# A two-layer hybrid decoder trunk: rows 0 to 63 and rows 64 to 127 of TensorE take turns in the products of 64 rows

## The chip, the cores and the metric

The kernel runs on one core of a Trainium2 chip. The metric is the device time of one execution in microseconds (us); lower is better. TensorE is called PE, its weight loads PEld, VectorE DVE, ScalarE ACT, GpSimd POOL; SP is the engine that issues the weight transfers.

## What is computed

Two layers, each a mixer and a feed-forward part, over 256 tokens of width 1024, all in f32. The mixer has an RWKV-7 branch with 8 heads of 64 and a gated DeltaNet branch with 4 heads of 128. The places that matter here are in the RWKV-7 branch:

```python
w_log = -jax.nn.softplus(-(w0 + jnp.tanh(wl) @ w_decay_up).astype(f32)) - 0.5
decay = jnp.exp(-jnp.exp(w_log))
a = jax.nn.sigmoid((a0 + al @ w_iclr_up).astype(f32))
...
def step(S, inp):
    r_t, w_t, k_t, v_t, a_t, b_t = inp
    sa = jnp.einsum('bhvk,bhk->bhv', S, a_t)
    S = S * w_t[:, :, None, :] + sa[..., None] * b_t[:, :, None, :] + v_t[..., None] * k_t[:, :, None, :]
    return S, jnp.einsum('bhvk,bhk->bhv', S, r_t)
```

Here `wl` and `al` have 64 columns each, so `wl @ w_decay_up` and `al @ w_iclr_up` (the low-rank products) contract over 64 rows. The kernel computes the recurrence in blocks of 128 tokens; for this it needs, for each head and block, the products of two key-like matrices (b and k, scaled by the decays) with two query-like ones (a and r, scaled likewise), which contract over the 64 entries of a head. The feed-forward part is a dense SwiGLU in layer 0 and the two best of 8 SwiGLU experts in layer 1.

## The kernel before

The program is written out engine by engine; each engine runs its own queue in program order, and semaphores tie the queues together. Weights come in slabs of 1 MB. SP issues the transfers, ACT makes a rounded high part of each slab (L1123, L1131, L1368), DVE the rest (`less_high`, L1468), and PE multiplies both with the activations. All PE matmuls go through the helper `mm` at L526, all transposes through L530. One f32 product is two PE instructions in the trace, each a weight load and a matmul.

A layer's mixer has these stages on PE: `project(L)` (23 slabs of w_in, with small products in between), `turn_tokens(L)` (transposes), `groups(L)` (the recurrences) and `finish_mixer(L)`.

Within `project`, the low-rank products stand between slabs 8 and 9. `lora_up` holds `w_decay_up` in rows 0 to 63 and `w_iclr_up` in rows 64 to 127; `LO` holds tanh(wl) and al in the same rows. Each half has NT = 4 products of 64 x 128 weights with 256 columns, first all four of rows 0 to 63 into PSUM banks 4 and 5, then all four of rows 64 to 127 into banks 6 and 7. `lora_done` counts the finished halves. ACT waits for it twice (sigmoids of the decays, then of the rates, L1171 and L1175).

`groups(L)` has three pairs of groups. In pairs 0 and 1 a group g = 2 * pair + s (s = 0, 1) is two RWKV heads, one (hh = 0) in rows 0 to 63 and one (hh = 1) in rows 64 to 127. In pair 2 it is two DeltaNet heads of 128 rows, whose order does not change. For each group there are 8 key-query products: 2 heads x 2 blocks c of tokens x 2 matrices (`BH`, `KH`), each with 256 columns (`AR`, its two matrices side by side). They stand in the order hh, c, matrix, so rows 0 to 63 have four products (eight instructions) in a row, and then rows 64 to 127. The group uses four of PSUM's eight banks, 4 s to 4 s + 3: hh of `BH` in bank 4 s + hh, of `KH` in bank 4 s + 2 + hh. The last product of the group raises `mat_done[s]`.

DVE waits for `mat_done[s]`, masks `BH`'s part (`masked`, L1660), cuts the diagonal blocks out (L1667), masks `KH`'s part (L1660), and does the same for s = 1. PE goes on with transposes of what L1667 made, s = 0 and then s = 1, and then with the products that invert the triangular matrices. There PE, DVE and ACT (copies out of PSUM, L1246) take turns until the group pair is done. In pair 0 PE waits ahead of the key-query products for ACT's copies of transposed tokens (L1233).

Of the kernel before, what the change touches and what calls it, by code (L numbers as in the profile page):

```python
# [28 lines left out]
P = 128  # L29
D = 1024  # L30
T = 256
# [3 lines left out]
NT = RW // P  # L35
# [84 lines left out]
def trunk(nc, x, norm1_g, w_in, tshift_mu, w0, w_decay_up, a0, w_iclr_up, w_gate_up, k_k, k_a, r_k, lnx_g, lnx_b,  # L120
          w_pa, conv_w, a_log, dt_bias, gdn_norm_g, w_pb, w_out, norm2_g, ffn_w_gate, ffn_w_up, ffn_w_down,
          moe_router, moe_w_gate, moe_w_up, moe_w_down, final_g, out, dbg=None):
    with ExitStack() as ctx:
# [6 lines left out]
        ps = ctx.enter_context(nc.psum_tensor("ps", [P, 8, 512], F32))  # L130
# [34 lines left out]
        def view(off, n, rows=P):  # L165
            return arena[0:rows, off:off + n]
# [22 lines left out]
        AR = view(o_AR, 2048).rearrange("p (q s n) -> p q s n", q=8, s=2)  # L189
        BH = view(o_BH, 1024).rearrange("p (q n) -> p q n", q=8)  # L190
        KH = view(o_KH, 1024).rearrange("p (q n) -> p q n", q=8)
# [6 lines left out]
        Q1, K1, V1 = view(o_QKV, 1024), view(o_QKV + 1024, 1024), view(o_QKV + 2048, 1024)  # L198
        KBQ = view(o_KBQ, 2048).rearrange("p (q s n) -> p q s n", q=8, s=2)
# [125 lines left out]
        lora_acted, lora_done = sem("lora_acted"), sem("lora_done")  # L325
# [43 lines left out]
        for phase, n, ring in ((("mix", 0), N_MIX, MIX_RING), (("ffn", 0), N_FFN, FFN_RING),  # L369
                               (("mix", 1), N_MIX, MIX_RING), (("moe", 1), N_FFN, FFN_RING)):  # L370
            for i in range(n):

                slot, s = i % ring, first[phase] + i
# [150 lines left out]
        def _(pe):  # L524
            def mm(out, lhsT, rhs, start=True, stop=True, **kw):
                return nc.tensor.matmul(out, lhsT, rhs, start=start, stop=stop, **kw)  # L526
# [67 lines left out]
            def project(L):  # L594
                norm(2 * L)
                pe.wait_ge(small_in[L], 64)
                pe.wait_ge(consts_made, 2)
                for o in range(9):
                    in_slab(L, o)

                pe.wait_ge(lora_acted, 2 * (L + 1))
                for lo, bank in ((0, 4), (64, 6)):
                    for t in range(NT):
                        last = mm(ps[:, bank + t // 2, (t % 2) * T:(t % 2 + 1) * T],
                                  lora_up[lo:lo + 64, t * P:(t + 1) * P], LO[lo:lo + 64, 0:T])
                    last.then_inc(lora_done, 1)
                in_slab(L, 9)
                in_slab(L, 10)
                pe.wait_ge(kk_squared, L + 1)
                pe.wait_ge(decay_sig, L + 1)  # L610
                token_sums(SQ, 4, 2).then_inc(kk_summed, 1)
                in_slab(L, 11)
                in_slab(L, 12)
                pe.wait_ge(rate_sig, L + 1)
                for t in range(NT):
                    last = mm(ps[:, 6 + t // 2, (t % 2) * T:(t % 2 + 1) * T],
                              gate_up[:, t * P:(t + 1) * P], LO[:, T:2 * T])
                last.then_inc(lora_done, 1)
                pe.wait_ge(kk_inverted, L + 1)
                spread_roots(SQ, (4, 5)).then_inc(kk_spread, 1)  # L620
                in_slab(L, 13)
                in_slab(L, 14)
                pe.wait_ge(kk_used, L + 1)
                pe.wait_ge(ab_split, 2 * (L + 1))
                for i in range(2):
                    for k in range(KT):
                        last = split_mm(ps[0:GH, 4, i * T:(i + 1) * T], w_ab_high[:, k, i * GH:(i + 1) * GH],
                                        w_ab_low[:, k, i * GH:(i + 1) * GH], mix_norm_high[:, k, :],
                                        mix_norm_low[:, k, :], k == 0, k == KT - 1)
                last.then_inc(ab_done, 1)  # L630
                for o in range(15, 17):
                    in_slab(L, o)
                pe.wait_ge(rk_ready, L + 1)
                pe.wait_ge(gate_kept, L + 1)
                head_sums(head_ones, SQ, 6).then_inc(rk_summed, 1)
                in_slab(L, 17)
                pe.wait_ge(qk_squared, 2 * L + 1)
                pe.wait_ge(ab_act, 3 * L + 3)
                pe.wait_ge(ab_dve, 3 * L + 1)
                token_sums(QSQ, 4, 1).then_inc(qk_summed, 1)  # L640
                in_slab(L, 18)
                pe.wait_ge(qk_squared, 2 * L + 2)
                pe.wait_ge(bonus_made, L + 1)
                token_sums(KSQ.rearrange("p q n -> p (q n)"), 6, 1).then_inc(qk_summed, 1)
                in_slab(L, 19)
                pe.wait_ge(qk_inverted, 2 * L + 1)
                spread_roots(q_root, (4, 5)).then_inc(qk_spread, 1)
                pe.wait_ge(qk_inverted, 2 * L + 2)
                spread_roots(k_root, (6, 7)).then_inc(qk_spread, 1)
                in_slab(L, 20)  # L650
                in_slab(L, 21)

                pe.wait_ge(qk_used, 2 * L + 2)
                pe.wait_ge(ab_dve, 3 * L + 3)
                for h in range(GH):
                    last = mm(ps[:, 4 + h, :], sel[:, h, :], GB)
                last.then_inc(spread, 1)
                in_slab(L, 22)

                pe.wait_ge(spread_kept, L + 1)  # L660
                for c in range(2):
                    last = mm(ps[:, 4, c * GH:(c + 1) * GH], GB[:, c * P:(c + 1) * P], ident[0:GH, 0:GH])
                last.then_inc(cols_turned, 1)
# [21 lines left out]
            def groups(L):  # L685

                for pair in range(3):
                    rw = pair < 2
# [30 lines left out]
                    for s in range(2):  # L719
                        g = 2 * pair + s  # L720
                        if pair:
                            pbase = sbase - (len(R_SUMS))
                            pe.wait_ge(mat_summed[s], pbase + RS_AT["o"])
                        elif s == 1:
                            pe.wait_ge(gdn_kept, L + 1)
                            pe.wait_ge(gdn_keyed, L + 1)
                            pe.wait_ge(cols_kept, L + 1)
                        if pair == 2 and s == 0:
                            pe.wait_ge(gdn_ready, L + 1)
                        for q in range(4):  # L730
                            hh, c = q // 2, q % 2
                            dst = ps[:, 4 * s + q // 2, (q % 2) * T:(q % 2 + 1) * T]
                            if rw:
                                r = slice(64 * hh, 64 * hh + 64)
                                last = mm(dst, BH[r, 2 * g + c, :], AR[r, 2 * g + c, :, :])
                                last = mm(ps[:, 4 * s + 2 + q // 2, (q % 2) * T:(q % 2 + 1) * T],
                                          KH[r, 2 * g + c, :], AR[r, 2 * g + c, :, :])
                            else:
                                h = 2 * (g - 4) + hh
                                last = mm(dst, K1[:, h * T + c * P:h * T + (c + 1) * P], KBQ[:, 2 * h + c, :, :])  # L740
                        last.then_inc(mat_done[s], 1)
                    for s in range(2):
                        summed_(s, "d")
                        for q in range(4):
                            last = turn(ps[:, 4 * s, q * P:(q + 1) * P], DG[s][:, q, 0:P])
# [5 lines left out]
                    if not rw:  # L751

                        for i in range(2):
                            last = mm(ps[:, 4 * i, :], head_ones[:], KK[:, i * 512:(i + 1) * 512])
# [15 lines left out]
                    for s in range(2):  # L770
                        summed_(s, "last1")
                        for q in range(4):
                            last = turn(ps[:, 4 * s, q * P:(q + 1) * P], DG[s][:, q, P:2 * P])
# [39 lines left out]
                    if rw:  # L813
                        for s in range(2):
                            for hh, cols, rows, n in heads(s):
                                last = mm(ps[:, 4 * s + 2 * hh, 0:n], MK[s][:, 2 * hh, 0:P], TV[:, 0, cols])
# [8 lines left out]
                    for s in range(2):  # L825
                        copied(s, "u0")
                        for hh, cols, rows, n in heads(s):
                            if rw:
                                dst = ps[rows, 4 * s + 2, 0:n]
                                mm(dst, TB[:, cols], UB[s][:, 2 * hh, 0:n], True, False)  # L830
                                last = mm(dst, TK[:, cols], TV[:, 0, cols], False, True)
                            else:
                                last = mm(ps[:, 4 * s + 2, hh * P:(hh + 1) * P], TKN[:, cols], UB[s][:, 2 * hh, :])
# [3 lines left out]
                    for s in range(2):  # L837
                        g = 2 * pair + s
                        copied(s, "s")
                        for hh, cols, rows, n in heads(s):  # L840

                            dst = ps[:, 4 * s + 2 * hh, 0:n] if rw else ps[:, 4 * s, hh * P:hh * P + n]
                            if rw:
                                mm(dst, AR[rows, 2 * g + 1, 0, :], SB[s][rows, 0, 0:n], True, False)
                                last = mm(dst, MK[s][:, 2 * hh + 1, 0:P], TV[:, 1, cols], False, True)
                            else:
                                last = mm(dst, KG[:, cols], SB[s][:, hh, :])
# [7 lines left out]
                    for s in range(2):  # L855
                        g = 2 * pair + s
                        copied(s, "u1")
                        for hh, cols, rows, n in heads(s):
                            for c in range(2):
                                q = 2 * hh + c  # L860
                                dst = ps[rows, 4 * s + 3, c * P:(c + 1) * P] if rw else \
# [4 lines left out]
                                if c == 1:  # L866
                                    if rw:
                                        last = mm(dst, SB[s][rows, 0, 0:n], AR[rows, 2 * g + 1, 1, :], False, True)
                                    else:
                                        last = mm(dst, SB[s][:, hh, :], QG[:, cols], False, True)  # L870
# [1080 lines left out]
```

## Time and profile before

| | us |
|---|---|
| median of 3 timed runs | 1928.33 (1927.53 to 1935.66) |
| span of the profiled execution | 1924.5 |
| PE busy in it | 1826.8 (95%) |
| PE weight loads busy | 1717.5 (89%) |
| DVE busy | 1225.6 (64%) |
| ACT busy | 1040.8 (54%) |

The span runs from the first to the last instruction of the profiled execution; the timed runs hold what lies around it too. PE busy means that at least one matmul is in flight, not that the array is full. A row of the time-ordered view merges equal instructions that follow each other: start, length of the whole, engine, line, operation, tiles, shape, count, and in brackets the engine's idle time before it and who ended that. An idle time "<-issue" was ended by nothing that the profile shows. The granted clock (PEclk) is a share of 2.4 GHz.

### The profile page before, as it was taken

The page shows a single profiled execution, that of the slowest core. Times are in us where ns is not written, and L with a number is a line of the kernel's source. Part 1 is how long each engine was busy: PE and PEld are TensorE (multiplying, and loading weights), DVE is VectorE, ACT ScalarE, POOL GpSimd, SP SyncE. Part 2 cuts the span into 40 slices and gives each one's busy share as a digit, 9 for nine tenths or more (in the row PEclk, how much of TensorE's full clock was granted, in tenths as well). Part 3 has the DMA queues.
Part 4 walks back from the last instruction along what each step waited for, and adds up shares of the span by engine and source line. Part 5 has one row for each costly group of instructions (what it writes and reads, how often), then busy time and mean ns, then how long its engine had stood idle before and what let it go on. Part 6 is the DMA issues. An engine that isn't in the chain of part 4 may idle for free.

```text
span 1924.5 us, 32295 instructions
## 1 busy us (share of the span) xinstructions
PE 1826.8 (95%) x13480; PEld 1717.5 (89%) x13480; DVE 1225.6 (64%) x1116; ACT 1040.8 (54%) x1039; POOL 22.5 (1%) x57
## 2 busy tenths in 40 slices
PE   6999999979999899899988899999999999999997
PEld 6999888979999899898888798989899998989896
DVE  4774433555443577333463687878787888878785
ACT  4564422434432556333332677767677767767674
POOL 3000000000000000000000000000000000000000
PEclk7999998999999899999997899999999999999998
DMA  5543000158550453300026798989999998989890
GB/s 167 176 125 128 23 1 1 37 178 289 186 187 23 125 161 116 103 1 1 1 88 215 254 359 300 362 295 361 311 345 335 322 362 295 361 296 360 298 361 23
DMA packets 295147, 381.60 MB, mean 198 GB/s; under 512 B 6449, under 2 KB 264678, under 8 KB 295062
## 3 DMA queue, kind: packets, MB, share of 16 engines
q1 hardware_dynamic: 293776, 378.56, 58.8%
q0 software_dynamic: 1104, 1.73, 0.3%
q8 instruction: 68, 1.11, 0.2%
q14 instruction: 17, 0.14, 0.0%
q10 hardware_dynamic: 182, 0.06, 0.0%
HBM read 379.27 MB, written 1.05 MB: 198 GB/s over the span
## 4 chain that ended last, share of the span: by engine, by line
PE 88%; DVE 5%; ACT 3%; DMA 2%; issue 1%; POOL 0%; ACTq 0%; DVEq 0%; POOLq 0%
PE ps L526 87%; PE ps L530 2%; DMA arena<-in_w_out_dram 1%; DVE arena L1660 1%; DVE low L1468 1%; ACT high L1368 1%; DMA arena<-in_w_in_dram 1%; DVE mix_low L1468 0%; ACT L1368 0%; DVE arena L1667 0%; DVE hT L1485 0%; DMA head_raw<-in_dt_bias_dram 0%; DVE arena L1699 0%; ACT mix_high L1123 0%; ACT fin_high L1131 0%
## 5 line engine op out<-in xcount | busy, mean ns | idle before, releaser
L1468 DVE TENSOR_TENSOR low<-arena,high 128x2048 fp32r<-128x2048 f32 x297 | 679.9, 2292 | 186.5 <-ACT high L1368 107.5
L1368 ACT ACTIVATE high<-arena 128x2048 fp32r<-128x2048 f32 x264 | 505.2, 1917 | 134.4 <-PE ps L526 134.3
L526 PE MATMUL ps<-high,XS_high 128*128 128x256 f32 x1408 | 407.6, 289 | 14.0 <-DVE low L1468 14.0
L526 PE MATMUL ps<-low,XS_high 128*128 128x256 f32 x1408 | 399.2, 284 | 0.0
L526 PE MATMUL ps<-high,XS_low 128*128 128x256 f32 x1408 | 399.1, 283 | 0.0
L526 PE MATMUL ps<-arena 128*128 128x128 f32 (+8 forms) x2264 | 319.8, 307 | 7.7 <-ACT arena L1233 4.0
L526 PEld LDWEIGHTS ps<-arena 128*128 128x128 f32 (+3 forms) x2264 | 280.2, 196 | 39.9 <-issue 21.7
L526 PEld LDWEIGHTS ps<-high,XS_high 128*128 128x128 f32 x1408 | 270.3, 192 | 25.4 <-DVE low L1468 18.5
L526 PEld LDWEIGHTS ps<-low,XS_high 128*128 128x128 f32 x1408 | 270.9, 192 | 2.8
L526 PEld LDWEIGHTS ps<-high,XS_low 128*128 128x128 f32 x1408 | 270.6, 192 | 0.0
L526 PE MATMUL ps<-mix_norm_high,mix_high 128*128 128x256 f32 x736 | 213.4, 290 | 4.9 <-DVE mix_norm_low L1468 4.9
L526 PE MATMUL ps<-mix_norm_low,mix_high 128*128 128x256 f32 x736 | 211.6, 287 | 0.0
L1246 ACT ACTIVATE arena<-ps 128x512 f32<-128x512 f32 (+2 forms) x188 | 94.3, 528 | 214.0 <-PE ps L526 128.9
L526 PE MATMUL ps<-mix_norm_high,mix_low 128*128 128x256 f32 x608 | 174.6, 287 | 0.0
L526 PEld LDWEIGHTS ps<-mix_norm_high,mix_high 128*128 128x128 f32 x736 | 143.2, 195 | 8.5 <-issue 8.4
L1468 DVE TENSOR_TENSOR mix_low<-arena,mix_high 128x2048 fp32r<-128x2048 f32 x44 | 100.5, 2289 | 69.1 <-ACT mix_high L1123 62.7
L526 PEld LDWEIGHTS ps<-mix_norm_low,mix_high 128*128 128x128 f32 x736 | 143.0, 194 | 0.5 <-issue 0.5
L526 PE MATMUL ps<-high,FH_high 128*128 128x512 f32 x352 | 139.0, 395 | 0.0
L526 PE MATMUL ps<-low,FH_high 128*128 128x512 f32 x352 | 138.0, 392 | 0.0
L526 PE MATMUL ps<-high,FH_low 128*128 128x512 f32 x352 | 137.1, 389 | 0.0
L526 PEld LDWEIGHTS ps<-mix_norm_high,mix_low 128*128 128x128 f32 x608 | 119.7, 197 | 0.0
L1699 DVE TENSOR_TENSOR arena<-ps,arena 128x512 f32<-128x512 f32 x72 | 49.8, 692 | 97.9 <-PE ps L526 97.8
(330 smaller groups left out, 2791.0 us busy)
## 6 DMA issues: line engine op xcount, KB each, us to landing
arena<-in_moe_w_gate_dram SPq DMA_DIRECT2D x88, 1024.0 KB, 5.4
arena<-in_moe_w_up_dram SPq DMA_DIRECT2D x88, 1024.0 KB, 5.7
arena<-in_moe_w_down_dram SPq DMA_DIRECT2D x88, 1024.0 KB, 5.3
arena<-in_w_in_dram SPq DMA_DIRECT2D x46, 1024.0 KB, 5.2
arena<-in_ffn_w_gate_dram SPq DMA_DIRECT2D x11, 1024.0 KB, 6.3
arena<-in_ffn_w_up_dram SPq DMA_DIRECT2D x11, 1024.0 KB, 5.5
arena<-in_ffn_w_down_dram SPq DMA_DIRECT2D x11, 1024.0 KB, 4.9
arena<-in_w_out_dram SPq DMA_DIRECT2D x8, 1024.0 KB, 5.1
```

What stands on the lines that cost most here:

```text
L526: return nc.tensor.matmul(out, lhsT, rhs, start=start, stop=stop, **kw)
L530: return nc.tensor.transpose(out, src, ident[0:n, 0:n])
L1246: run(dst, src, ACT.Copy).then_inc(mat_copied[s], 1)
L1368: run(high[i % HIGHS], slab(slot), ACT.Copy).then_inc(slab_high, 1)
L1468: return tt(dst, src, high_part.bitcast(F32), ALU.subtract)
L1660: return tt(dst, src, mask, ALU.mult)
L1699: tt(Gm, ps[:, 4 * s + 3, :].rearrange("p (q n) -> p q n", q=4), Gm, ALU.add).then_inc(mat_summed[s], 1)
```

## The change

Two loops are reordered. In the low-rank products the loop over the halves goes inside the loop over t; each half's last product still raises `lora_done`. In the key-query products of the RWKV heads the loop over the two heads goes innermost, so that products of rows 0 to 63 and of rows 64 to 127 stand alternately. The products, their operands and their PSUM places are the same, as are the semaphores and the branch for the 128-row heads.

```diff
-                for lo, bank in ((0, 4), (64, 6)):
-                    for t in range(NT):
+                for t in range(NT):
+                    for lo, bank in ((0, 4), (64, 6)):
                         last = mm(ps[:, bank + t // 2, (t % 2) * T:(t % 2 + 1) * T],
                                   lora_up[lo:lo + 64, t * P:(t + 1) * P], LO[lo:lo + 64, 0:T])
-                    last.then_inc(lora_done, 1)
+                        if t == NT - 1:
+                            last.then_inc(lora_done, 1)
...
-                        for q in range(4):
-                            hh, c = q // 2, q % 2
-                            dst = ps[:, 4 * s + q // 2, (q % 2) * T:(q % 2 + 1) * T]
-                            if rw:
-                                r = slice(64 * hh, 64 * hh + 64)
-                                last = mm(dst, BH[r, 2 * g + c, :], AR[r, 2 * g + c, :, :])
-                                last = mm(ps[:, 4 * s + 2 + q // 2, (q % 2) * T:(q % 2 + 1) * T],
-                                          KH[r, 2 * g + c, :], AR[r, 2 * g + c, :, :])
-                            else:
+                        if rw:
+                            for c in range(2):
+                                for bank, w in ((0, BH), (2, KH)):
+                                    for hh in range(2):
+                                        r = slice(64 * hh, 64 * hh + 64)
+                                        last = mm(ps[:, 4 * s + bank + hh, c * T:(c + 1) * T],
+                                                  w[r, 2 * g + c, :], AR[r, 2 * g + c, :, :])
+                        else:
+                            for q in range(4):
+                                hh, c = q // 2, q % 2
                                 h = 2 * (g - 4) + hh
-                                last = mm(dst, K1[:, h * T + c * P:h * T + (c + 1) * P], KBQ[:, 2 * h + c, :, :])
+                                last = mm(ps[:, 4 * s + q // 2, (q % 2) * T:(q % 2 + 1) * T],
+                                          K1[:, h * T + c * P:h * T + (c + 1) * P], KBQ[:, 2 * h + c, :, :])
                         last.then_inc(mat_done[s], 1)
```

## Rows read from the trace of the kernel before

**Rows 1.** The page's head: span, busy time and share, the chain by engine.
```profile
span 1924.5 us, 32295 instructions
...
PE 1826.8 (95%) x13480; PEld 1717.5 (89%) x13480; DVE 1225.6 (64%) x1116; ACT 1040.8 (54%) x1039; POOL 22.5 (1%) x57
...
PE 88%; DVE 5%; ACT 3%; DMA 2%; issue 1%; POOL 0%; ACTq 0%; DVEq 0%; POOLq 0%
```
**Rows 2.** Chain that ended last, in order of time: start us, us, what.
```profile
28.67 128.29 PE ps L526 x1036
156.97 5.76 DMA arena<-in_w_in_dram
...
167.16 25.93 PE ps L526 x168
...
199.06 4.08 PE ps L526 x19
...
203.17 1.24 DVE arena L1660
...
208.16 1.12 PE ps L530 x4
...
241.49 17.22 PE ps L526 x107
...
258.73 1.24 DVE arena L1660
...
807.31 4.66 PE ps L526 x19
...
812.00 1.24 DVE arena L1660
```
**Rows 3.** Timeline of PE, the gate's low-rank products, 128 rows, layer 0.
```profile
109.95 1.89 PE L526 MATMUL ps<-arena,gate_up 128*128 128x256 f32 x8
```
**Rows 4.** Timelines of layer 0's low-rank stage: all, two stretches of loads, two instants, ACT.
```profile
82.31 2.96 PE L526 MATMUL ps<-arena,lora_up 64*128 64x256 f32 x16
...
82.31 0.94 PEld L526 LDWEIGHTS ps<-arena,lora_up 64*128 64x128 f32 x5
...
83.28 0.94 PEld L526 LDWEIGHTS ps<-arena,lora_up 64*128 64x128 f32 x8
...
82.63 0.38 PE L526 MATMUL ps<-arena,lora_up 64*128 64x256 f32 x1
...
83.28 0.59 PE L526 MATMUL ps<-arena,lora_up 64*128 64x256 f32 x3
...
84.95 1.57 ACT L1171 ACTIVATE arena<-ps,vec 128x256 f32<-128x256 f32 x4
```
**Rows 5.** Busy time by stretch: from:to, length, engines' busy us (count), PEclk, DMA, GB/s.
```profile
199.06:200.75 1.69, 1.69 (x11) 1.57 (x12) 0.00 (x0) 0.87 (x1) 0.00 (x0) 1.00 0.00 0
200.80:203.17 2.37, 2.37 (x14) 2.09 (x11) 0.00 (x1) 0.00 (x0) 0.00 (x0) 0.50 0.00 0
255.72:258.73 3.01, 3.01 (x23) 2.77 (x23) 0.43 (x2) 0.00 (x0) 0.00 (x0) 1.00 0.00 0
807.31:808.30 0.99, 0.99 (x6) 0.87 (x7) 0.00 (x0) 0.86 (x1) 0.00 (x0) 1.00 0.00 0
808.40:811.70 3.30, 3.30 (x17) 3.01 (x16) 0.00 (x0) 0.00 (x0) 0.00 (x0) 0.50 0.00 0
```
**Rows 6.** Timeline behind layer 0's second key-query stage: DVE's masks, PE's return.
```profile
260.60 2.35 DVE L1660 TENSOR_TENSOR arena<-ps,later 128x1024 f32<-128x1024 f32 x2
...
263.73 0.66 PE L530 MATMUL ps<-ident,arena 128*128 128x128 f32 x4 [2.34 <-DVE arena L1667]
```
**Rows 7.** Timeline: idle time at the start and the end of key-query stages.
```profile
199.06 6.55 PE L526 MATMUL ps<-arena 64*128 64x256 f32 x32 [2.02 <-ACT arena L1233]
...
205.54 0.42 PEld L530 LDWEIGHTS ps<-ident,arena 128*128 128x128 f32 x4 [0.33 <-issue]
...
255.72 4.51 PEld L526 LDWEIGHTS ps<-arena 64*128 64x128 f32 x32 [0.17 <-issue]
```

## The prediction

> **What bounds the kernel now.** I read the page's head first: TensorE (PE) is busy 95% of the span and holds 88% of the chain that ended last [rows 1]. So time leaves only where PE gets through its own queue sooner, or where PE waits for someone who in turn waits for it. Then I read that chain in order of time around the edited places. The low-rank products lie inside a long piece that is all PE, 28.67 to 156.96, which hands over to a w_in transfer that PE itself releases [rows 2]. The key-query products are links of the chain in both layers: PE from 199.06, VectorE (DVE) at 203.17, PE again at 208.16; PE to 258.71, DVE at 258.73, PE at 263.73; in layer 1 PE from 807.31 and DVE from 812.00 [rows 2, 6]. Only the first part (s = 0) of each key-query stage is a link: DVE starts on it, does s = 0 and then s = 1, five DVE operations in all, and 4.99 us after its start PE goes on. The second part (s = 1) runs under these and is not late.
>
> Next I asked how fast the narrow products run. An f32 product is two instructions in the trace, each a weight load and a matmul. With all 128 rows, eight of the same width (gate_up, 256 columns) take 1.89 us [rows 3], and one lasts 0.38 us (by its mean), so they follow each other at (1.89 - 0.38) / 7 = 0.216 us. At that pace the 16 narrow ones of the low-rank stage would take 0.38 + 15 x 0.216 = 3.6 us; they took 2.96 [rows 4]. The reason stands in the weight loads. 
>
> **The low-rank products.** Nothing is added or removed: 16 instructions per layer in another order. The second half begins 0.97 us after the first now. Afterwards it begins as soon as its weights are in. No row shows two halves begun together; where both run, the loads follow each other at some 0.94 / 8 = 0.12 us [rows 4], about half a step of 0.216, so I bound the lag by half a step and a whole one, 0.11 to 0.22 us. Gain 0.97 - 0.22 = 0.75 to 0.97 - 0.11 = 0.86, and I take the middle, 0.81 per layer, **1.6 us** for two. It is on the path: behind it PE has no wait until 167.16 in layer 0, and that wait hangs on a w_in transfer that begins when a piece of PE's work ends [rows 2]; layer 1 has the same piece. If ScalarE, DVE or that transfer held their old times instead, the gain would be 0, which is the lower bound. The first signal of this stage (decay rates) moves from the eighth instruction issued to the fifteenth, but those of rows 0 to 63 end when they did before. The eighth of them starts at 0.32 + 6 x 0.216 = 1.62 us, 83.93, and ScalarE takes its result up only at 84.95 [rows 4], after its own work. So about 0.6 us cover the move (with 0.42 us from a start to its reader, below); without the cover the signal would come one instruction of the other half later, 0.22 us at most.
>
> **Key-query products, second pair of heads' groups (pair = 1).** The granted clock is 1.00, and DVE starts 3.01 us after PE; the stretch from 255.72 to 258.73 runs from the one to the other, and layer 1 has a second one like it [rows 5]. The model above gives the last start at 0.97 + 0.32 + 6 x 0.216 = 2.59 us (0.32: first to second matmul of a half, 82.31 to 82.63 [rows 4]), and 0.42 us from there to DVE. The change takes away the same 0.75 to 0.86. DVE starts at 3.01 - 0.81 = 2.20 us. Gain 0.81 per layer, **1.6 us** for two. What is late next: DVE wants s = 1 after three operations on s = 0, from 258.73 to about 261.8 (260.60 and half of 2.35) or 3.1 us [rows 6]; its 16 instructions need 8 x 0.216 = 1.7 us, or 3.4 at half the clock. So s = 1 stays covered at full clock and would cost up to 0.3 us at half.
>
> **Key-query products, first pair (pair = 0).** PE stood 2.02 us ahead of it in layer 0 [rows 7], and the granted clock falls from 1.00 to 0.50 (2.4 to 1.2 GHz) within the stage: at 200.77 in layer 0 and at 808.35 in layer 1, between the stretches shown [rows 5]. DVE starts after 4.11 and 4.69 us [rows 2]. The new order needs 2.20 us of full clock. Layer 0: 1.71 us at full, the other 0.49 at half, 1.71 + 0.98 = 2.69, gain 4.11 - 2.69 = 1.42; the same sum for the old order gives 1.71 + 2 x 1.30 = 4.31 where 4.11 was measured, so like against like it is 1.62; I take 1.5. Layer 1: 1.04 + 2 x 1.16 = 3.36, gain 4.69 - 3.36 = 1.3. Together **2.8 us**. Bounds: with the clock at 1.00 both stages need 2.20, gain 1.9 + 2.5 = 4.4; with the clock at 0.50 throughout both need 4.4, gain -0.3 + 0.3 = 0.
>
> TensorEngine Tiling in the Trainium skill (section Key Properties) says that a change of tiling mode drains the array, while another tile of the same mode does not. The trace agrees on the first: where the shape changes, PE stands 0.17 and 0.33 us [rows 7]. On the second it agrees too, as the other half began at 83.28 with three of the first half's still to come [rows 4].
>
> TensorE: Matmul & The Clock Gate in the Trainium skill (Part 3, span model) puts some 4 ns between the starts of matmuls in different row groups. By that the lag would be nearly 0, each of the six stages would give 0.16 us more, and the time would be 1.0 us lower. No row here shows it.
>
> **Sum.** 1.6 + 1.6 + 2.8 = 6.0 us off a span of 1924.5 [rows 1]. The median of the timed runs, 1928.33, is 3.8 us above that span; I leave that as it is: 1928.3 - 6.0 = **1922.3 us**.
>
> **Rivals.**
> 1. The low-rank gain is hidden (DVE or the transfers hold their times). For it: the chain does pass a w_in transfer at 156.97 [rows 2]. Against it: PE has no wait before, and PE's own work releases that transfer. 6.0 - 1.6 = 4.4 us, 1923.9.
> 2. The clock eats part of it. PE ends its products sooner and still waits 2.34 us for DVE [rows 6], so its idle share grows. A further 3.4 us at 0.50, as in layer 1's stage, costs 1.7 us; one or two of them, 1924 to 1925.7. Against it: the idle time itself hardly grows.
> 3. The clock helps: pair 0 falls into full clock in both layers (4.4 instead of 2.8) and one or two more slow stretches vanish, 1.7 each: 6.0 + 1.6 + 1.7 to 3.4, 9.3 to 11.0 us, 1917.3 to 1919.
> 4. It does not do what it says: the halves pair up no better than now because the look-ahead isn't what limits them. Gain 0, 1928.3. Against it: loads go from five to eight per 0.94 us as soon as both halves are in sight [rows 4].
> 5. Slower: every switch of half drains the array. Then nothing overlaps: at pair 1 DVE starts at 0.32 + 14 x 0.216 + 0.42 = 3.76 us, plus seven switches at 0.17 (the cheaper stand at a change of shape [rows 7]) = 4.95, that is +1.94; the same for the low-rank stage (3.34 + 1.19 against 2.59), and 1.5 times that, 2.9, at pair 0 (4.11 and 4.69 against 3.01 now). 2 x (1.94 + 2.9 + 1.94) = 13.6, 1941.9. With c per switch it is 5.2 + 49 c (5.2 from 3.76 - 3.01 and 3.34 - 2.59, counted alike; 49 is seven switches times 1 + 1.5 + 1 in two layers), so it passes 9.6 us (0.5%) from c = 0.09 us on. Against it: the first half's last products were not held up when the second began [rows 4].
>
> **How the numbers follow.** Forecast 0.63 (1920.5 with all upper bounds, 1.7 + 1.7 + 4.4 = 7.8 us, to 1926.8 with the least of pair 1 alone, 1.5), rival 1 0.10, rival 2 0.08, rival 3 0.10, rival 4 0.05, rival 5 0.04. The range takes in the forecast's own, rivals 1 and 2 and the nearer part of rival 3, and leaves out the rest: 1918.5 to 1927.5. A measurement of this kernel tells about 0.5%, 9.6 us, from no change. Below 1918.7 lies most of rival 3: faster 0.09; slower is rival 5: 0.04; same 0.87.
>
> **What would show it.** In the changed kernel's profile the 16 low-rank instructions should take about 2.1 to 2.2 us instead of 2.96, weight loads should come at the faster pace from the start, and DVE should start 2.1 to 2.3 us after PE at pair 1, with five operations and 4.99 us to PE's return unchanged. At pair 0 it should be 2.2 to 3.4 us by the clock. Loads still in two paces, or stands of 0.1 us and more between products, would prove me wrong on the mechanism; a wait of PE at 167 that is longer by what the low-rank stage saved would prove me wrong on the path.

## The result, and the profile after

The changed kernel takes 1919.04 us (median of 7 runs, 1916.07 to 1919.88) against 1928.33 (7 runs, 1923.56 to 1935.66): ratio 0.9946, interval 0.9931 to 0.9962. That is 9.3 us by the medians and 10.4 by the ratio, where 6.0 were forecast. The time lies within the range, but the ratio is just beyond the 0.5% (9.6 us) that I had set as the least that can be told from no change, and "same" had 0.87 of my chances. The interval reaches to both sides of that limit. The profiled execution's span fell from 1924.5 to 1914.0, by 10.5 us.

The mechanism first. The low-rank stage of layer 0 in the timeline of the changed kernel (all of it, the loads of two stretches, one instant on TensorE, the first product of the next slab, ScalarE), to be read against [rows 4]:

```profile
82.26 0.95 PEld L526 LDWEIGHTS ps<-arena,lora_up 64*128 64x128 f32 x10
...
83.23 0.63 PEld L526 LDWEIGHTS ps<-arena,lora_up 64*128 64x128 f32 x6
...
82.26 0.49 PE L526 MATMUL ps<-arena,lora_up 64*128 64x256 f32 x2
...
84.19 0.39 PE L526 MATMUL ps<-mix_norm_high,mix_high 128*128 128x256 f32 x1
...
84.90 1.57 ACT L1174 ACTIVATE arena<-ps,vec 128x256 f32<-128x256 f32 x4
```

Ten loads stand where five stood, and the instant just after the start already shows two matmuls in flight: their starts lie 0.01 us apart, for the whole stage. In the kernel before, the next slab's first product stands here:

```profile
85.21 0.39 PE L526 MATMUL ps<-mix_norm_high,mix_high 128*128 128x256 f32 x1
```

From the stage's start to that product it was 85.21 - 82.31 = 2.90 us and is 84.19 - 82.26 = 1.93. That is **0.97 us**, the whole of the old lag; I had expected 0.81. ScalarE takes the first signal up at 84.90, still after its own work.

The chain of the changed kernel in order of time (start, us, what), to be read against [rows 2], and the busy time by stretch of the four key-query stages, from TensorE's start to VectorE's, against [rows 5]:

```profile
28.81 127.13 PE ps L526 x1036
...
166.39 24.50 PE ps L526 x168
...
196.86 3.67 PE ps L526 x16
...
200.56 1.24 DVE arena L1663
...
205.56 0.66 PE ps L530 x4
...
237.53 16.30 PE ps L526 x104
...
253.85 1.24 DVE arena L1663
```
```profile
197.05:200.38 3.33, 3.33 (x18) 2.70 (x19) 0.00 (x0) 0.68 (x1) 0.00 (x0) 0.50 0.00 0
251.80:253.85 2.05, 2.05 (x19) 1.85 (x20) 0.43 (x2) 0.00 (x0) 0.00 (x0) 1.00 0.00 0
799.93:801.15 1.22, 1.22 (x12) 1.11 (x14) 0.00 (x0) 0.87 (x1) 0.00 (x0) 1.00 0.00 0
801.25:802.57 1.32, 1.32 (x10) 1.08 (x8) 0.00 (x1) 0.00 (x0) 0.00 (x0) 0.50 0.00 0
852.44:854.49 2.05, 2.05 (x20) 1.85 (x21) 0.43 (x2) 0.00 (x0) 0.00 (x0) 1.00 0.00 0
```

At pair 1 VectorE starts after 2.05 us instead of 3.01, in both layers: 0.96 us. At pair 0 it is 200.56 - 196.86 = 3.70 instead of 4.11 (the clock was low from the start this time) and 802.57 - 799.93 = 2.64 instead of 4.69. From VectorE's start to TensorE's return it is 205.56 - 200.56 = 5.00 us, as before. So the six stages give 2 x 0.97 + 2 x 0.96 + 0.41 + 2.05 = **6.3 us** in this pair of executions. The other 4.2 of the 10.5 us lie between the stages. Worked out from the starts of the stages in both traces:

| start of | before | after | difference | gained in the stages up to there | the rest, so far |
|---|---|---|---|---|---|
| low-rank, layer 0 | 82.31 | 82.26 | -0.05 | 0 | -0.05 |
| pair 0, layer 0 | 199.06 | 196.86 | -2.20 | 0.97 | -1.23 |
| pair 1, layer 0 | 255.72 | 251.80 | -3.92 | 1.38 | -2.54 |
| low-rank, layer 1 | 692.73 | 686.12 | -6.61 | 2.34 | -4.27 |
| pair 0, layer 1 | 807.31 | 799.93 | -7.38 | 3.31 | -4.07 |
| pair 1, layer 1 | 863.24 | 852.44 | -10.80 | 5.36 | -5.44 |
| end | 1924.5 | 1914.0 | -10.5 | 6.32 | -4.2 |

The work between the stages is the same, instruction for instruction. What differs is the granted clock. By the clock records of the two traces, 133.1 us behind the first low-rank stage are at 0.50 before and 126.3 after, and 5.8 of these 6.8 us lie outside the key-query stages. Where TensorE works it loses half of such time, so this makes up to 2.9 of the 4.2 us (an estimate); the rest is not accounted for. Busy time by stretch, first of the kernel before, from the low-rank stage to pair 0 and from pair 0 to pair 1 of layer 0 (length, busy time of PE, PEld, DVE, ACT and POOL, then PEclk):

```profile
82.30:199.00 116.70, 113.60 (x885) 106.95 (x884) 70.18 (x91) 67.27 (x77) 2.54 (x4) 0.97 0.42 132
199.06:255.70 56.64, 54.31 (x400) 49.91 (x400) 20.55 (x26) 17.18 (x35) 0.00 (x0) 0.88 0.00 1
...
183.80:190.40 6.60, 6.60 (x29) 6.01 (x29) 2.36 (x2) 2.05 (x2) 0.00 (x0) 0.50 0.19 72
```

and the same of the changed kernel:

```profile
82.20:196.80 114.60, 111.25 (x886) 104.97 (x884) 70.13 (x91) 67.27 (x77) 2.55 (x4) 0.99 0.43 134
196.86:251.80 54.94, 51.95 (x400) 47.23 (x400) 20.54 (x26) 17.18 (x35) 0.00 (x0) 0.91 0.00 1
...
183.50:186.70 3.20, 3.20 (x15) 3.20 (x16) 1.00 (x1) 2.05 (x2) 0.00 (x0) 0.50 0.25 98
186.90:190.40 3.50, 3.50 (x32) 3.50 (x31) 1.16 (x2) 0.00 (x0) 0.00 (x0) 1.00 0.00 0
```

Where the old kernel ran from 183.8 to 190.4 at 0.50 with TensorE busy throughout, the new one has 1.00 again from 186.9 on, and 0.99 instead of 0.97 over the stretch. Whether the change brings that, or another execution of the same program would have had it too, these two traces can't tell.

### The profile page after: what moved, and what is told of

The parts are those of the page before. It is cut to its first block, busy times and chain, and to the rows that moved or that the text cites. A ratio compares the mean times of both kernels' runs of the same rounds, so it can differ in the third digit from the quotient of the medians.

```text
span 1914.0 us, 32295 instructions
## 1 busy us (share of the span) xinstructions
PE 1816.5 (95%) x13480; PEld 1707.4 (89%) x13480; DVE 1225.5 (64%) x1116; ACT 1040.8 (54%) x1039; POOL 22.6 (1%) x57
## 4 chain that ended last, share of the span: by engine, by line
PE 88%; DVE 5%; ACT 3%; DMA 2%; issue 1%; POOL 0%; ACTq 0%; DVEq 0%; POOLq 0%
PE ps L526 87%; PE ps L530 2%; DMA arena<-in_w_out_dram 1%; DVE arena L1663 1%; DVE low L1471 1%; ACT high L1371 1%; DMA arena<-in_w_in_dram 1%; DVE mix_low L1471 0%; ACT L1371 0%; DVE arena L1670 0%; DVE hT L1488 0%; DMA head_raw<-in_dt_bias_dram 0%; DVE arena L1702 0%; ACT mix_high L1126 0%; ACT fin_high L1134 0%
## 5 line engine op out<-in xcount | busy, mean ns | idle before, releaser
L526 PE MATMUL ps<-arena 128*128 128x128 f32 (+8 forms) x2264 | 313.2, 306 | 7.7 <-ACT arena L1236 4.0
L526 PEld LDWEIGHTS ps<-arena 128*128 128x128 f32 (+3 forms) x2264 | 273.4, 195 | 40.3 <-issue 21.7
```

## The experiments

**Theory A**: the halves run side by side as far as TensorE's look-ahead reaches; the six stages give what the traces show, and the rest is where the granted clock happened to fall, which differs from run to run. **Theory B**: the rest follows steadily from the change, because the work behind it moves to another place or meets fewer stretches at half clock. **Theory C**: the low-rank gain is lost on the way to pair 0.

### One part at a time, and the change once more

e1: only the first hunk of the diff, put into the kernel before.

> The kernel before with the low-rank products alone in the new order. The changed kernel's trace shows this stage 0.97 us shorter per layer, on PE's path. Theory A (the six stages give 6.3 us, and the other 4 us of the result come from where the granted clock happened to fall and differ from run to run): 1.9 us faster than before, within about 3 us by the clock. Theory B (the rest is a steady follow-on of this stage, since all behind it moves to another place): 4 to 6 us faster. Theory C (slabs and VectorE hold their times): no gain.

Measured: 1924.51 us (12 runs) against 1929.22 (35 runs), ratio 0.9975 (0.9960 to 0.9989), so 2.1 to 7.7 us. The stage is 0.97 us shorter in both layers. Theory C falls. By the interval the time gained is just above the 1.9 us of the two stages; the medians lie 4.7 us apart, which is what Theory B expected and still within the 3 us that Theory A left to the clock.

e2: only the second hunk.

> The kernel before with the key-query products alone in the new order. Theory A: the four stages give 0.96 + 0.96 at full clock and 0.4 + 2.1 in the profiled pair, 4.4 us, and at full clock throughout 3.8; so 4 to 4.5 us faster, within about 3 us by the clock. Theory B (a steady follow-on of these stages through fewer stretches at half clock): 8 us faster or more.

Measured: 1923.05 us (12 runs), ratio 0.9966 (0.9952 to 0.9980), 3.9 to 9.3 us. VectorE starts after 2.05 us at pair 1, twice, and after 2.05 and 2.96 at pair 0. The interval holds the stages' own 4.7 (0.96 x 2 and 2.8, below) and Theory B's 8, so it decides nothing between the two.

e4: the change once more, with the same runs of before.

> The changed kernel once more, against the kernel before on this chip. Theory A: the six stages give the same steps again (0.97 at full clock, more at half), but the stretches at half clock lie elsewhere and the profiled rest of 4 us comes out as another number; the ratio lies between 0.994 and 0.997. Theory B: the rest is again near 4 us and the ratio again 0.994 to 0.995.

Measured: 1918.91 us (12 runs), ratio 0.9950 (0.9933 to 0.9966). The result stands, and the two parts add up within their errors (4.8 + 6.6 by their ratios, 9.6 together). This execution found all four key-query stages at full clock:

```profile
197.28:199.32 2.04, 2.04 (x18) 1.85 (x20) 0.00 (x0) 0.86 (x1) 0.00 (x0) 1.00 0.00 0
252.34:254.39 2.05, 2.05 (x19) 1.85 (x20) 0.43 (x2) 0.00 (x0) 0.00 (x0) 1.00 0.00 0
804.91:806.96 2.05, 2.04 (x18) 1.85 (x20) 0.00 (x0) 0.87 (x1) 0.00 (x0) 1.00 0.00 0
859.98:862.02 2.04, 2.04 (x19) 1.85 (x20) 0.42 (x1) 0.00 (x0) 0.00 (x0) 1.00 0.00 0
```

Against [rows 5] its stages gave 8.6 us, and yet its span is 1921.9, 2.6 us below 1924.5. The rest came out as +6.0 us here and -4.2 us in the first pair: in single executions it is no constant, as Theory A says. Behind the first low-rank stage this trace has 142.7 us at 0.50, against 126.3 in the first trace of the same program. But the 12 runs still lie 10.3 us below the kernel before by the medians and 9.6 by the ratio. What differs from run to run should cancel there, so Theory A leaves some 3 us unexplained; as the interval begins at 6.6 us, about what the stages give, a steady part as in Theory B is not shown either.

### A coarser alternation

e3: the changed kernel with blocks of two products in the key-query stages, and an uneven order in the low-rank stage.

```diff
-                for t in range(NT):
-                    for lo, bank in ((0, 4), (64, 6)):
+                for lo, bank, t in ((0, 4, 0), (0, 4, 1), (0, 4, 2), (64, 6, 0),
+                                    (0, 4, 3), (64, 6, 1), (64, 6, 2), (64, 6, 3)):
...
-                                for bank, w in ((0, BH), (2, KH)):
-                                    for hh in range(2):
+                                for hh in range(2):
+                                    for bank, w in ((0, BH), (2, KH)):
```

> The changed kernel with a coarser alternation: key-query products in blocks of two products (four instructions) of a half, and the low-rank products as three of the first half, one of the second, one of the first, three of the second. Look-ahead theory (PE reaches four instruction pairs past the one that runs): in the key-query stages the second half still begins within 0.02 us of the first and the 32 instructions' starts still span 3.35 us at full clock; in the low-rank stage the second half begins with the first's third instruction, at 0.54 us, and the last start is at 0.54 + 0.32 + 6 x 0.216 = 2.16 us (1.62 in the changed kernel, 2.59 before). Rival (what counts is that a half's product stands right behind the other's): the key-query stages fall back by about half, to some 4 us. Time: 1.1 us above the changed kernel by the look-ahead theory.

Its timeline, low-rank stage of layer 0 (all; the loads of the first half alone; the loads from where the second half joins), then the chain at pair 1 of layer 0, where TensorE began at 253.39:

```profile
82.11 2.53 PE L526 MATMUL ps<-arena,lora_up 64*128 64x256 f32 x16
...
82.11 0.51 PEld L526 LDWEIGHTS ps<-arena,lora_up 64*128 64x128 f32 x3
...
82.64 1.38 PEld L526 LDWEIGHTS ps<-arena,lora_up 64*128 64x128 f32 x12
...
253.39 3.43 PEld L526 LDWEIGHTS ps<-arena 64*128 64x128 f32 x32 [0.17 <-issue]
```
```profile
255.53 1.24 DVE arena L1662
```

The second half joins with the first one's third instruction, at 82.64 - 82.11 = 0.53 us (0.54 expected), and the whole takes 2.53 us: a last start at 2.16, as worked out, and the 0.38 of one matmul. In the key-query stage the halves begin together although four instructions of one stand ahead of the other; VectorE starts after 255.53 - 253.39 = 2.14 us, 0.09 behind the finest alternation. So it is the look-ahead that counts, some four instruction pairs past the one that runs, and not the strict turn; the rival falls. The kernel before fits this too: there the other half's first instruction is the ninth, and it began with the fifth. The time was 1921.25 us (10 runs), ratio 0.9959 (0.9942 to 0.9976), between the parts and the whole: 2.3 us above the changed kernel by the medians, where 1.1 was expected, but the intervals of the two overlap.

### The same program twice

e5: the kernel before, unchanged.

> The kernel before, unchanged, timed against itself. Every theory expects a ratio of 1.000 within 0.0015. Its profile is a second look at the old order: the low-rank stage and pair 1 as before (last starts at 2.59 and 4.54 us), while Theory A expects other stretches at half clock, and a span that differs from 1924.5 by some us with no change in the program; Theory B (the rest of 4 us is steady) expects the same stretches within the same stages and a span within 1 us.

Measured: ratio 0.9997 (0.9984 to 1.0010). Its span is 1924.9, within 0.4 us of the first, as Theory B expected and Theory A did not, but the stretches are not the same, as Theory A expected (from the low-rank stage to pair 0 and from pair 0 to pair 1, layer 0; then from pair 0 to pair 1, layer 1):

```profile
82.40:197.50 115.10, 112.20 (x885) 105.66 (x884) 70.20 (x91) 67.34 (x77) 2.56 (x4) 0.99 0.43 133
197.58:251.80 54.22, 51.43 (x400) 47.09 (x400) 20.55 (x26) 17.16 (x35) 0.00 (x0) 0.94 0.00 1
...
804.27:861.90 57.63, 54.80 (x400) 50.10 (x400) 20.54 (x26) 17.17 (x35) 0.00 (x0) 0.88 0.00 1
```

With no instruction changed the first stretch is 1.6 us shorter at a clock of 0.99 instead of 0.97, and the second 2.4 us at 0.94 instead of 0.88. The gain that the first pair of traces shows between the stages has this size. Over the whole execution such differences cancelled here: behind the first low-rank stage this trace has 133.3 us at 0.50, the first one 133.1. Of the old order six pair 0 stages are now traced (time to VectorE's start): 4.11 and 4.69, in e1 4.45 and 3.00, in e5 3.00 and 4.67, mean 3.99. Of the new order there are six as well, e3 left out: 3.70 and 2.64, in e2 2.05 and 2.96, in e4 2.04 and 2.05, mean 2.57. So pair 0 gives 1.4 us a stage on the mean, 2.8 for two: the term that I had forecast.

### Keeping TensorE at work where it waits

e6 and e7: the kernel before and the changed one, with products that nobody reads put into idle time of TensorE. The edit, the same in both:

```diff
+            def filler(bank, n):
+                for i in range(n):
+                    mm(ps[:, bank, 256:384], ident[:], ident[:])
...
+                pe.wait_ge(cols_kept, L + 1)
+                filler(4, 8)
                 pe.wait_ge(rw_kept, L + 1)
...
                             last = turn(ps[:, 4 * s, q * P:(q + 1) * P], DG[s][:, q, 0:P])
                         last.then_inc(mat_done[s], 1)
+                        if rw and s == 0:
+                            filler(1, 8)
```

> The kernel before plus products that nobody reads, 8 of 128 x 128 (16 instructions, 1.75 us at full clock) in two idle places of TensorE: behind the transposes ahead of the first key-query stage (idle 2.0 us) and behind the transposes of s = 0 in pairs 0 and 1 (idle 2.3 us). Theory A says that these idle times bring the half-clock stretches at the first key-query stage and behind it (200.8 and 207.6, 808.3): with them filled pair 0 runs at full clock and VectorE starts 3.01 us after TensorE instead of 4.11 and 4.69; 4 us faster or so (2.8 in the two stages and 1.7 for a stretch behind). Rival: the clock falls all the same, and the products, slowed to half, push the stage back: 0 to 4 us slower.

> The changed kernel with the same unread products. Theory A: pair 0 at full clock, VectorE starts 2.05 us after TensorE; against the same filling of the kernel before 6 x 0.97 = 5.8 us faster, which is the change without the clock's part. If the extra 3 to 4 us of the result are a steady gift of the clock, the two filled kernels lie closer together than the unfilled ones (10 us): 6 us. If they are not of the clock, the distance stays at 9 to 10 us.

Measured: e6 1918.32 us (7 runs) against 1930.61 (18 runs), ratio 0.9946 (0.9926 to 0.9966); e7 1910.86 (6 runs), ratio 0.9900 (0.9877 to 0.9922). The kernel before gains 10 us by the ratio and 12 by the medians through work that nobody needs, where some 4 were expected. Its two pair 0 stages, busy time by stretch from TensorE's start to VectorE's, and then the timeline of TensorE around the first:

```profile
195.70:198.70 3.00, 3.00 (x22) 2.77 (x23) 0.00 (x1) 0.86 (x1) 0.00 (x0) 1.00 0.00 0
799.29:802.29 3.00, 3.00 (x22) 2.77 (x23) 0.00 (x0) 0.86 (x1) 0.00 (x0) 1.00 0.00 0
```
```profile
193.51 1.95 PE L526 MATMUL ps<-ident 128*128 128x128 f32 x16
195.70 4.91 PE L526 MATMUL ps<-arena 64*128 64x256 f32 x32 [0.23 <-ACT arena L1242]
200.71 0.66 PE L530 MATMUL ps<-ident,arena 128*128 128x128 f32 x4
201.20 1.95 PE L526 MATMUL ps<-ident 128*128 128x128 f32 x16
203.69 0.66 PE L530 MATMUL ps<-ident,arena 128*128 128x128 f32 x4 [0.55 <-DVE arena L1676]
```

The idle time ahead of the stage is 0.23 instead of 2.02 us, the one behind it 0.55, and the clock is 1.00 in both stages, which take the 3.00 us that pair 1 always took. In e7 all four stages take 2.04 to 2.05. In e6 to e9 together all eight traced pair 0 stages ran at 1.00 throughout; without the filling the clock fell in eight of fourteen (four of six in the old order, three of six in the new, one of two in e3). So the idle time beside pair 0 brings the low clock there, though not in every execution. That explains only a part of the gain: 2.8 us against the first trace, 2.0 against the mean of six. The trace of e6 shows the rest at other places: behind the first low-rank stage 119.6 us stand at 0.50 instead of 133.1, worth up to 6.8 us in all, and its span is 8.4 us shorter. Why stretches far from the filling get a better clock stays open.

e8 and e9: two idle places more.

```diff
-                        if rw and s == 0:
-                            filler(1, 8)
+                        if s == 0:
+                            filler(1, 8 if rw else 5)
...
+                filler(5, 8)
                 pe.wait_ge(hn_act, 4 * L + 3)
                 token_sums(QSQ, 4, 1).then_inc(hn_summed, 1)
```

> The kernel before with unread products in two idle places more: 5 of 128 x 128 behind the transposes of s = 0 in pair 2 (idle 1.2 us) and 8 at the end of the mixer, where TensorE waits 2.0 us for ScalarE. If half-clock time follows idle time, the stretches at 316.8, 368.0, 924.4 and 975.6 of the kernel before shrink or go and the time falls by up to 3 us more than with the first two places (which gave a ratio of 0.9946); if those stretches belong to the narrow products around them, nothing is gained.

> The changed kernel with the same four fillings. Against e8 the six stages give 6 x 0.97 = 5.8 us where all of them run at full clock. If the change's further 3 to 4 us come from the clock, and the filling has already taken these, the distance between the two filled kernels is 5.8 within 2 us (the first two filled ones lay 7.5 apart by their medians); if the further part is something steady beside the clock, it stays at 9 to 10.

Measured: 1918.46 us (7 runs, ratio 0.9947, 0.9927 to 0.9967) and 1912.34 (6 runs, 0.9923, 0.9896 to 0.9950), against 1930.14. The further filling gains nothing more by the medians, although the four stretches that it was to remove are gone in the trace of e8, which is 2.7 us shorter than that of e6. Why the runs don't show that is open.

The distance between the two orders is 6.1 us here and 7.5 in the first pair, 6.4 with both pairs taken together (medians 1918.4 of 14 runs and 1912.0 of 12; 95% interval 4 to 9 us). Full clock in all stages makes 5.8, and 9 to 10 is what the unfilled kernels show, at the edge of that. The traces are clearer. Behind the first low-rank stage e6 and e7 have the same time at 0.50 (119.6 and 119.7 us), and so have e8 and e9 (106.0 and 105.9); from that stage's start to the end the changed order is 6.6 and 5.7 us shorter. With as much time at half clock, the change gives about what its own six stages give in both pairs of executions.

That does not settle why the unfilled kernels lie 9.3 to 10.4 us apart where the stages give 2 x 0.97 + 2 x 0.96 + 2.8 = 6.7. The mean granted clock of the timed runs (0.9616 over 35 runs of the kernel before, 0.9632 over 12 of the changed one in e4) can't tell it, because the start of the execution is mixed into it. Ahead of the first low-rank stage four of the eleven traces have 20.5 us at 0.50 and seven have none, and the stage begins at about the same time:

```profile
0.00:82.00 82.00, 65.49 (x484) 64.58 (x485) 40.56 (x48) 40.04 (x50) 18.48 (x51) 0.88 0.56 175
```
```profile
0.00:82.00 82.00, 65.45 (x477) 64.44 (x478) 39.91 (x48) 40.05 (x50) 18.56 (x51) 1.00 0.57 175
```

The first row is the kernel before, the second e4, and yet their low-rank stages begin at 82.31 and 83.06. This alone moves the mean clock by 0.005, three times the difference of 0.0016. Nor do the traces behind the first low-rank stage show a better clock on the mean: 133.1 and 133.3 us at 0.50 in the old order, 126.3 and 142.7 in the new. So in the first pair of executions the clock made most of what came on top of the stages; on the mean of many runs the intervals begin at 6.6 to 7.3 us and the cause of any steady part stays open.

The fastest version is the changed kernel with the first filling (e7), 1.0% below the kernel before.

## Why the prediction was wrong

**What bounds the kernel**: right. All six stages were on the path, and "low-rank gain hidden" (rival 1) fell with e1. One stage did not pass on all of it: TensorE's wait ahead of 166.39 grew from 1.00 to 1.24 us, so that in layer 0 about 0.7 of the 0.97 us came through at that place.

**The look-ahead**: right, and e3 measured it where I had only read it out of the order of the loads.

**The lag of the second half**, "0.11 to 0.22 us", was mis-sized. I took half a step of 0.216 to a whole one from the pace of the loads. It is 0.01 us, so each stage gives 0.96 to 0.97 us at full clock where I had 0.81, and over six stages the sum is 1.0 us too small. No row had shown two halves begun together; ten loads now stand in 0.95 us where five stood, so the two halves' loads do not wait for each other. The sentence that I set apart, by TensorE: Matmul & The Clock Gate in the Trainium skill (Part 3, span model), had it: some 4 ns between starts, 1.0 us more. The trace agrees, with 0.01 us.

**Pair 0**, "2.8 us": the number came out on the mean of six stages each (2.8), while the single pair of executions gave 0.41 + 2.05 = 2.46. There is luck in that. I had let the clock fall at the instants of the first trace; in the changed kernel it fell elsewhere, and not at all in three of six stages. The old order's mean is 3.99 where I had counted with 4.40, the new one's 2.57 where I had some 3.0, and the two errors cancel.

**The sum**, "6.0 us": two steps failed. One is the lag above. The other is that I put everything between the stages at nothing and left the clock there to rivals 2 and 3 (0.08 and 0.10). With the lag put right the sum is 7.0 us, 1921.3; the result lies 2.3 us lower. In the profiled pair 4.2 us came from between the stages, of which the time at 0.50 explains up to 2.9. Whether the change brings a part of that in every execution is not shown. e5 shows how far one trace can mislead here: single stretches of an unchanged program differ by 2.4 us with the clock. A range for the clock belonged on the forecast itself; it would have left more than 0.09 for a gain above 9.6 us.

**Rivals 4 and 5** (no pairing; a drain at every switch) fell: 16 instructions with 15 changes of half start within 1.62 us. That bears out TensorEngine Tiling (Array Packing) in the Trainium skill (Key Properties): another tile of the same mode costs no drain. The stand at a change of shape is still there (0.17 us at 253.39 in e3).

## What to carry to other kernels

Here products of 64 rows in different halves of the array ran fully side by side, but only as far as TensorE looks ahead: blocks of two f32 products (four instructions) did nearly as well as strict turns, blocks of four lost 0.97 us each time. Look in the trace for the place where the other half's weight loads begin, not for the order in the program. And where TensorE waits some 2 us beside small products, see what the granted clock does there before costing anything else: idle time can cost more than its own length, and products that nobody reads, put into it, gave 10 to 12 us of 1930 here.

## What I had not expected of the hardware

Two halves' matmuls start 0.01 us apart and keep that for 16 instructions, at 0.216 us each: twice the rate of the 128-row products of the same width [rows 3]. And 24 unread f32 products per layer (48 instructions, 16 of them in 1.95 us), put into idle time, shortened the kernel before by 0.5%, as much as the whole change did. The granted clock stayed at 1.00 through the two stages that had lost it, and behind the first low-rank stage the trace has 119.6 us at 0.50 instead of 133.1.
